# A decoder step with expert retrieval on one Trainium2 core: the second and third block's attention stages and copies are planned at other slots

## Chip, cores, metric

One core of a Trainium2 chip runs the whole kernel in one launch. The metric is the device time of that launch in microseconds (us). The kernel before took 3116.61 us (median of three runs, 3115.0 to 3118.82).

## The reference, cut to what matters

```python
def _mixer(x, mem_k, mem_v, lru_buf, h0, sc_buf, lp):
    proj = jnp.einsum('bsd,de->bse', x, lp['w_in'])
    ...
    y_lru = h * jax.nn.gelu(gate)             # short conv, gated linear scan over time
    y_sc = sc_b * u                           # width-3 conv of sc_c * sc_x
    sc = jnp.einsum('bshd,bmhd->bhsm', qh, mem_k) * (MEM_HD ** -0.5)
    y_mem = jnp.einsum('bhsm,bmhd->bshd', jax.nn.softmax(sc, axis=-1), mem_v)
    y = jnp.concatenate([_rmsnorm(y_lru, ...), _rmsnorm(y_sc, ...), _rmsnorm(y_mem, ...)], axis=-1)
    return jnp.einsum('bse,ed->bsd', y, lp['w_out']), ...

def _peer(x, wq, keys, u_tab, v_tab):         # 8 heads, 128 x 128 product keys, 16384 experts
    qb = (x @ wq).reshape(tokens, 8, 2, 128)
    sk = jnp.einsum('thpd,hpkd->thpk', qb, keys)
    v1, i1 = lax.top_k(sk[:, :, 0], 16)
    v2, i2 = lax.top_k(sk[:, :, 1], 16)
    top_s, ci = lax.top_k((v1[..., :, None] + v2[..., None, :]).reshape(..., 256), 16)
    e = ...                                   # 16 experts for each token and head
    act = jax.nn.gelu(jnp.einsum('td,thkd->thk', x, u_tab[e]))
    return jnp.einsum('thk,thkd->td', softmax(top_s) * act, v_tab[e])
```

The layer is `x1 = LN1(alpha*x + mixer(x))`, `y = LN2(alpha*x1 + peer(x1))`, all in float32, for 1024 prompt tokens and 64 sample tokens, with `D_MODEL` 1024. Each token has 8 heads x 16 experts, and each expert is one row of `u_tab` and one of `v_tab`, 4 KB each.

## The kernel before

**The main loop.** After a prologue that computes the mixer of the first three token tiles, every engine runs a loop over the same 1088 slots (`NSLOT`). Slot n handles one gather, 128 (token, expert) pairs. GpSimd (POOL) issues one indirect DMA (L731) that brings 128 rows of 8 KB, u and v side by side, into `ring[n % 8]`. VectorE (DVE) multiplies the u half by the replicated token rows and sums it (the dot, L1742). ScalarE (ACT) scales a mask by the gate (`gated`, L1299), takes the gelu of the dot (`gel`, L1301) and multiplies them into 32 columns of weights (`wset`, L1306, four buffers). TensorE (PE) multiplies `wset` with the v half and accumulates (the combine, L1056, two instructions, which the profile lists as x4). A ring buffer is free again when its combine is done: POOL's gather n waits on `used`, which is the count of finished combines, until combine(n-8) is through. ACT's wset(n) waits for combine(n-4). On PE combine(n) is written in the loop's step n+1, so that work planned for PE's slot n stands behind combine(n-1), while work planned for DVE's slot n stands behind dot(n), and for ACT's slot n behind wset(n).

**Work between the slots.** The router of coming tiles (top-16 searches L1603 to L1609 and index arithmetic L1622 to L1663 on DVE, an exp on ACT L1265, `select` L1020 on PE, `copy_idx` L1670 on DVE, `copy_gates` L1270 on ACT), the replication of token rows (L1038 on PE, copied by ACT L1277), and the layer norms sit between slots by rules of their own.

**The later blocks.** The tokens' mixer is computed in three blocks (`BLOCKS`) of three tiles each. The second and third (b = 1, 2) are computed in the main loop, and `plan_later_block` writes for every engine a list of entries (slot, block, name, argument) with `put`, counted from `BASE[b]` = 80 and 368. A list is sorted by slot, and each engine works through its own in that order with `stepper` (L316): an entry starts when its slot has come and the one before it has ended. An entry can have several pieces, and after each the next one waits for its pace, half a slot for most on PE (`half`, the projections: four pieces of a projection are spread over two slots) and on DVE (convolution, scan, short conv). So an entry whose predecessor is still being paced stands later than its number. This is the loop of it:

```python
            if state[1] is None:
                if state[0] == len(entries) or entries[state[0]][0] > n:
                    return
                s, b, name, arg = entries[state[0]]
                state[1], state[2] = run(b, name, arg), max(s, n)
            if state[2] > n:
                return
            if next(state[1], "end") == "end":
                state[0], state[1] = state[0] + 1, None
            elif n >= 0:
                state[2] += pace(*entries[state[0]][1:3])
```

**The stages that the change touches.** One round of attention (6 rounds in block 1, 4 and a last one in block 2) is a chain across three engines: scores `as` on PE (L805), maximum `mx` on DVE (L1503, L1505), exponential `ex` on ACT (L1161, with a table load), reciprocal and scaling `nz` on DVE (L1511, L1514), transpose `at` on PE (L816), copy `tc` on ACT (L1170), product with the values `av` on PE (L827), copy `ty` on DVE (L1522). PE's `at` waits for DVE's `nz`, by a semaphore that counts DVE's stages in their order. Other copies by ACT from PE's results are `z` (output products, L1205), `xe` (transposed x1, L1214), `we` (queries, L1230 and L1231) and `lb` (two norms' rows spread over the partitions, PE L955, ACT L1251). Other names of the lists that the text uses: `half` and the projections on PE (L758), the convolution `cv` (L1385, L1389), the state update `re` (L1455 to L1465) and the short convolution `sh` (L1472 to L1494) on DVE, and the tanh and square-root stages of the gates on ACT (L1152 and others), which load tables too.

Of the kernel before, what the change touches and what calls it, by code (L numbers as in the profile page):

```python
# [64 lines left out]
def window(u):  # L65

    t, k = UNIT[u]
    if t == 0:
        return ((None, 0), (None, 0), (34, 15), (49, 15))[k]
    if t == 1:  # L70
        return 64 + 16 * k, 16
    if t == 3:
        return 320 + 16 * k, 16
    return 128 * (t - 1) + 32 * k, 32
# [32 lines left out]
def stored(t):  # L107

    return t in (0, 2, 4, 5)
# [8 lines left out]
def put(eng, step, b, name, arg=0):  # L118
    PLAN[eng].append((step, b, name, arg))


def plan_norm(b, ti, x):

    for half in range(2):
        put("dve", x + half / 2, b, "ls", (ti, half))
    put("dve", x + 1, b, "l1", ti)
    put("act", x + 3, b, "dv", ti)
    for half in range(2):
        put("dve", x + 4 + half / 2, b, "l2", (ti, half))


def plan_later_block(b):

    o = BASE[b]
    put("sp", o - 6, b, "xT")
    put("sp", o + 150, b, "ln")
    for i, (name, c) in enumerate(PROJ[b]):
        put("pe", o + 8 * i, b, "half", (name, c))
        put("pe", o + 8 * i + 4, b, name, c)
        put("act", o + 8 * i + (6 if i < 14 else 7), b, name, c)  # L140
    for c in range(CL):
        x = o + 16 + 24 * c
        put("dve", x + 9, b, "cv", c)
        put("pe", x + 15, b, "gr", c)
        put("act", x + 15, b, "sr", c)
        put("pe", x + 15, b, "gi", c)
        put("act", x + 15, b, "si", c)
        put("act", x + 16, b, "ta", c)
        put("dve", x + 18, b, "ra", c)
        put("dve", x + 20, b, "rc", c)  # L150
        put("act", x + 23, b, "sd", c)
        put("dve", x + 25, b, "re", c)
    put("dve", o + 89, b, "sh", 0)
    put("dve", o + 128, b, "sh", 1)

    def attend(r, x):
        put("dve", x + 1, b, "mx", r)
        put("act", x + 2, b, "ex", r)
        put("dve", x + 3, b, "nz", r)
        put("pe", x + 5, b, "at", r)  # L160
        put("act", x + 6, b, "tc", r)

    for r in range(ROUNDS[b]):
        x = o + 18 + 16 * r
        put("pe", x, b, "as", r)
        attend(r, x)
        put("pe", x + 8, b, "av", r)
        put("dve", x + 9, b, "ty", r)
    x = o + 140
    if b == 2:  # L170
        put("dve", o + 15, b, "q2")
        for i in range(4):
            put("pe", o + 78 + 8 * i, b, "ss", i)
            put("pe", o + 114 + 8 * i, b, "sv", i)
        put("act", o + 104, b, "cs")
        put("pe", o + 106, b, "sr4")
        attend(ROUNDS[b], o + 106)
        put("dve", o + 139, b, "ty", ROUNDS[b])
        x = o + 150
    for g, at, no in ((G_LRU, 116.5, 120), (G_MEM, 118 if b == 1 else 142, 124 if b == 1 else 145), (G_SC, 133, 136)):  # L180
        for k in GROUPS[g][1]:
            put("act", o + int(at) - 1, b, "sq", (k, 1))
        put("pe", o + at, b, "nm", (g, 1))
        put("act", o + int(at) + (3 if g == G_LRU else 2), b, "rm", (g, 1))
        put("dve", o + no, b, "no", (g, 1))
    for half in range(2):
        for kp in range(4):
            put("pe", x + 28 * half + 6 * kp, b, "oq", (half, kp))
        for ti in range(3):
            put("act", x + 28 * half + 24, b, "z", (ti, half))  # L190
    x += 56
    for i in range(4):
        put("pe", x - 2 + i, b, "lb", (1, i))
        put("act", x - 1 + i, b, "lb", (1, i))
    if b == 1:
        for i in range(4):
            at = o + 29 + (0, 2.5, 16, 18.5)[i]
            put("pe", at, b, "lb", (2, i))
            put("act", int(at) + 1, b, "lb", (2, i))
    for ti in range(3):  # L200
        plan_norm(b, ti, x + 6 * ti)
        if stored(3 * b + ti):
            put("sp", x + 6 * ti + 6, b, "s1", ti)
        else:
            put("act", x + 14 if b == 1 else x + 6 * ti + 9, b, "ro", ti)
        for hh in range(2):
            put("pe", x + 6 * ti + 6 + hh, b, "xt", (ti, hh))
            put("act", x + 6 * ti + 7 + hh, b, "xe", (ti, hh))
    plan_queries(b, x + 21, 4)


def plan_queries(b, x, each):

    for side in range(SIDES if b else SIDES // 2):
        put("pe", x + each * side, b, "wq", side)
        put("act", x + each * (side + 1), b, "we", side)

# [150 lines left out]
def build(nc, A, O):  # L370
# [15 lines left out]
    r = Carver(a.arena, 0)  # L386
# [22 lines left out]
    q2 = a.take(CM * SB * 2 * SS).rearrange("p (c b g t) -> p c b g t", c=CM, b=SB, g=2)  # L409
# [157 lines left out]
    def per(u):  # L567
        return 1 if window(u)[1] == 32 else 2

    def piece_step(u, i):  # L570

        return 2 + i // per(u)
# [6 lines left out]

    def sel_step(u):  # L580
        return piece_step(u, P_GATE) + 2

    def last_y(eng, i):

        r0, hp = TILES * P, P // 2
        eng.dma_start(O["y"][r0:r0 + hp, i * HALF:(i + 1) * HALF], x1_half(TILES, 0)[i * hp:(i + 1) * hp, :]).then_inc(st_y, 16)
# [496 lines left out]
    def _(act):  # L1083
# [188 lines left out]
        def copy_rep(g):  # L1272

            act.wait_ge(xr_mm, g + 1)
            if g >= 2:
                act.wait_ge(dots, min(n for n in range(NSLOT) if SLOT[n][4] == g - 1))
            A_(xrep[g % 2], xr, ACT.Copy).then_inc(xr_cp, 1)  # L1277
# [14 lines left out]
        u = 0  # L1292
        for n in range(NSLOT):
            t, c_, m_, h, g, i = SLOT[n]
            if i == min(1, len(GROUPS_OF[g][3]) - 1) and g + 1 < len(GROUPS_OF):
                copy_rep(g + 1)
            col = h * 16 + c_ * 4 + m_
            act.wait_ge(gT_ready, UNIT.index((t, h // 2)) + 1)
            A_(gated[n % SETS][:, :], masks[:, m_, :], ACT.Copy, scale=gT[t % 2][:, col:col + 1]).then_inc(weights, 1)  # L1299
            act.wait_ge(dots, n + 1)  # L1300
            A_(gel[:, n % COLS:n % COLS + 1], acts[:, n % COLS:n % COLS + 1], ACT.Gelu).then_inc(gelus, 1)  # L1301
            act.wait_ge(weights, n + 1)
            act.wait_ge(gelus, n + 1)
            if n >= SETS:
                act.wait_ge(used, n - SETS + 1)
            A_(wset[n % SETS][:, :], gated[n % SETS][:, :], ACT.Copy, scale=gel[:, n % COLS:n % COLS + 1])\  # L1306
                .then_inc(sets, 1)
            if n in AT:
                u = AT[n]
            if u:  # L1310
                at = n - window(u)[0]
                if at == exp_step(u):
                    softmax_exp(u)
                if at == sel_step(u) + 2:
                    copy_gates(u)
            if t >= 1 and n - TILE_END[t - 1] == FINISH + 1:
                dev2(t - 1)
            mix(n)
# [6 lines left out]
    def _(dve):  # L1325
# [408 lines left out]
        u, pieces, closing = 0, iter(()), iter(())  # L1734
        for n in range(NSLOT):
            t, c_, m_, h, g, i = SLOT[n]
            if i == 0:
                dve.wait_ge(xr_cp, g + 1)
            if n >= COLS:
                dve.wait_ge(gelus, n - COLS + 1)  # L1740
            dve.wait_ge(gath[n % RING], 16 * (n // RING + 1))
            V.tensor_tensor_reduce(out=ring[n % RING][:, 0:D], in0=ring[n % RING][:, 0:D], in1=xrep[g % 2], scale=1.0,  # L1742
                                   scalar=0.0, op0=ALU.mult, op1=ALU.add,
                                   accum_out=acts[:, n % COLS:n % COLS + 1]).then_inc(dots, 1)
            if t < TILES and n == SIDE_END[t] + 4:
                residual(t, 0)
            if t >= 1 and n - TILE_END[t - 1] == SECOND:
                closing = finish(t - 1)
                next(closing)
            elif t >= 1 and n - TILE_END[t - 1] >= FINISH:  # L1750
                if n - TILE_END[t - 1] != FINISH + 1:
                    next(closing, None)
            if n in AT:
                u = AT[n]
                pieces = route(u)
            elif u:
                at = n - window(u)[0]
                if at >= 2:
                    for _ in range(per(u)):
                        next(pieces, None)  # L1760
                if at == sel_step(u) + 1:
                    copy_idx(u)
            mix(n)
        for _ in finish(TILES):
# [86 lines left out]
```

## Time and profile before

| what | value |
|---|---|
| median of three runs | 3116.61 us (3115.0 to 3118.82) |
| profiled execution | 3113.92 us, span 3112.1 us |
| PE busy | 2504.1 us, 80% of the span |
| DVE busy | 2146.2 us, 69% |
| ACT busy | 1323.0 us, 43% |
| POOL busy | 1273.2 us, 41% |
| DMA moved | 1236.40 MB, mean 397 GB/s |
| granted TensorE clock, mean | 0.86 |

Busy shares are averages over the span. A share of 80% does not make PE the bound: the table's rows have to be read beside the DMA engines' share in each stretch (windows) and beside who waits for whom (waits). A clock of 0.86 is a mean between two levels, 1.2 and 2.4 GHz: the same instruction takes about twice as long at the lower one.

### The profile page before, as it was taken

To read this page: it belongs to the slowest core of one execution; us is meant where nothing else is said; L and a number is where in the kernel's file an instruction comes from. 1 tells how busy PE (TensorE), PEld (TensorE's weight loads), DVE (VectorE), ACT (ScalarE), POOL (GpSimd) and SP (SyncE) were. 2 spreads that over 40 slices of the span, in tenths; PEclk is the share of its full clock that TensorE was granted. 3 is DMA by queue.
4 is the path that set the end of the run, shared out by engine and by line. 5 is a ranking of instruction groups with operands and counts; after the bars stand their busy time and mean duration, and the time that the engine had idled before them with its cause. 6 is when DMAs were issued, how large, how long until landed. Compare 5 with 4: busy or idle time off the path is not lost. (4 is left out here: it accounts for less than half of the span.)

```text
span 3112.1 us, 35134 instructions
## 1 busy us (share of the span) xinstructions
PE 2504.1 (80%) x10252; PEld 734.7 (24%) x10252; DVE 2146.2 (69%) x4925; ACT 1323.0 (43%) x4059; POOL 1273.2 (41%) x1092
## 2 busy tenths in 40 slices
PE   9989988898887997878867879876676666666776
PEld 5633322222221332223322223311111111110010
DVE  3676779888756477887776686676667666764554
ACT  2354455555435343554543353343333333333333
POOL 0034443444444444444444444444444444444443
PEclk9999999999997998999989879966776677777666
DMA  5489999999999999999999999999999999999997
GB/s 218 135 316 384 411 419 410 378 412 420 420 420 418 420 420 420 412 403 399 419 420 415 420 391 420 420 422 421 421 420 412 416 421 415 418 417 422 416 413 319
DMA packets 184150, 1236.40 MB, mean 397 GB/s; under 512 B 21011, under 2 KB 21267, under 8 KB 44179
## 3 DMA queue, kind: packets, MB, share of 16 engines
q0 software_dynamic: 156672, 1140.92, 89.0%
q1 hardware_dynamic: 27062, 92.58, 7.8%
q8 instruction: 82, 1.34, 0.2%
q14 instruction: 110, 0.90, 0.1%
q10 hardware_dynamic: 224, 0.66, 0.1%
HBM read 1226.91 MB, written 7.17 MB: 397 GB/s over the span
## 5 line engine op out<-in xcount | busy, mean ns | idle before, releaser
L731 POOL DMA_INDIRECT arena<-in_uv,idxT x1088 | 1273.0, 1170 | 1813.7 <-PE ps L1056 1570.2
L1742 DVE CUSTOM_DVE_ANT_0 arena<-arena 128x1024 f32<-128x1024 f32 x1088 | 1327.6, 1224 | 788.5 <-DMA arena<-in_uv,idxT 718.2
L1056 PE MATMUL ps<-arena,wset 128*32 128x512 f32 x4352 | 1372.3, 737 | 578.9 <-ACT wset L1306 570.1
L1301 ACT ACTIVATE gel<-acts 128x1 f32<-128x1 f32 x1088 | 219.0, 201 | 1427.1 <-DVE acts L1742 1422.1
L1056 PEld LDWEIGHTS ps<-arena,wset 128*32 128x32 f32 x4352 | 175.4, 118 | 1484.3 <-ACT wset L1306 1283.9
L1306 ACT ACTIVATE wset<-gated,gel 128x32 f32<-128x32 f32 x1088 | 349.6, 321 | 90.5 <-ACT gel L1301 1.8
L1299 ACT ACTIVATE gated<-arena,gT 128x32 f32<-128x32 f32 x1088 | 334.5, 307 | 0.1
L758 PE MATMUL ps<-arena 128*128 128x384 f32 (+1 forms) x768 | 306.5, 520 | 6.8 <-DMA arena<-in_w_in 6.8
L942 PE MATMUL ps<-arena 128*128 128x384 f32 (+3 forms) x896 | 287.3, 449 | 0.7 <-DVE small L1505 0.7
L1038 PE MATMUL ps<-arena 32*128 32x512 f32 x704 | 241.9, 769 | 1.3 <-ACT arena L1277 0.9
L942 PEld LDWEIGHTS ps<-arena 128*128 128x128 f32 x896 | 146.1, 190 | 199.0 <-issue 153.4
L758 PEld LDWEIGHTS ps<-arena 128*128 128x128 f32 x768 | 136.3, 199 | 230.2 <-issue 181.4
L1277 ACT ACTIVATE arena<-ps 128x1024 f32<-128x1024 f32 x176 | 177.4, 1008 | 27.4 <-PE ps L1038 27.2
L1038 PEld LDWEIGHTS ps<-arena 32*128 32x128 f32 x704 | 61.6, 213 | 152.3 <-issue 141.3
L1301 ACT ACT_TABLE_LOAD x75 | 96.2, 1283 | 1.3
L913 PE MATMUL ps<-arena 128*128 128x512 f32 x160 | 92.8, 663 | 0.0
L1742 DVE DVE_READ_ACCUMULATOR2_ANT acts<- 128x1 f32 x1088 | 89.2, 82 | 0.0
L1603 DVE MAX8 val<-ps 128x8 f32<-128x128 f32 x136 | 40.1, 295 | 10.6 <-PE ps L997 8.6
L1020 PE MATMUL ps<-consts,eg 128*32 128x16 f32 x2176 | 37.2, 192 | 8.8 <-issue 8.1
L890 PE MATMUL ps<-arena 128*128 128x512 f32 x96 | 43.6, 600 | 0.0
L1265 ACT ACT_TABLE_LOAD x33 | 42.3, 1283 | 0.6
L1651 DVE TENSOR_TENSOR arena<-arena,idxf 128x1024 f32<-128x1024 f32 x34 | 41.5, 1221 | 0.4
(189 smaller groups left out, 1555.6 us busy)
## 6 DMA issues: line engine op xcount, KB each, us to landing
arena<-in_wq SPq DMA_DIRECT2D x56, 512.0 KB
arena<-in_w_in SPq DMA_DIRECT2D x47, 512.0 KB
arena<-in_uv,idxT POOLq DMA_INDIRECT x1088
arena<-in_w_outs SPq DMA_DIRECT2D x24, 512.0 KB, 8.5
arena<-in_xT SPq DMA_DIRECT2D x4, 768.0 KB, 9.5
out_y<-arena SPq DMA_DIRECT2D x17, 128.0 KB
arena<-in_wkv SPq DMA_DIRECT2D x1, 2048.0 KB, 15.3
scratch_x<-arena SPq DMA_DIRECT2D x4, 512.0 KB, 3.3
```

What stands on the lines that cost most here:

```text
L731: pool.indirect_dma_start(out=ring[n % RING], out_offset=None, in_=A["uv"], in_offset=bass.IndirectOffsetOnAxis(ap=idxT[t % 2][:, col:col ...
L758: last = mm(out_, w_[:, kk, :], x_[:, kk, :], start=kk == 0, stop=kk == KD - 1)
L890: last = mm(o_, x8(zone2, b)[:, k, ti * P:(ti + 1) * P], w_, start=k == every[0], stop=k == every[-1])
L913: last = mm(bank[MB[ti]], y_, w_[:, k2, :], start=k == 0, stop=k == KD - 1)
L942: last = mm(o_[:, 0:hi - lo], w_[:, k, :], x8(zone2, b)[:, k, lo:hi], start=k == 0, stop=k == KD - 1)
L1038: last = mm(xr[:, hf * HALF:(hf + 1) * HALF], sel_s[lo:lo + 32, m_, :], x1_half(t, hf)[lo:lo + 32, :], start=True, stop=True)
L1056: last = mm(ps[r0:r0 + 32, hf * HALF:(hf + 1) * HALF], wset[n % SETS][:, :], v[:, hf * HALF:(hf + 1) * HALF], start=first, stop=final)
L1277: A_(xrep[g % 2], xr, ACT.Copy).then_inc(xr_cp, 1)
L1299: A_(gated[n % SETS][:, :], masks[:, m_, :], ACT.Copy, scale=gT[t % 2][:, col:col + 1]).then_inc(weights, 1)
L1301: A_(gel[:, n % COLS:n % COLS + 1], acts[:, n % COLS:n % COLS + 1], ACT.Gelu).then_inc(gelus, 1)
L1306: A_(wset[n % SETS][:, :], gated[n % SETS][:, :], ACT.Copy, scale=gel[:, n % COLS:n % COLS + 1])\
L1742: V.tensor_tensor_reduce(out=ring[n % RING][:, 0:D], in0=ring[n % RING][:, 0:D], in1=xrep[g % 2], scale=1.0, scalar=0.0, op0=ALU.mult, op1 ...
```

## The change

The change writes other slot numbers into the plan of blocks 1 and 2. In `attend`, the entries behind the scores move 1 or 2 slots later (`mx` +1 to +2, `ex` +2 to +3, `nz` +3 to +5, `at` +5 to +6, `tc` +6 to +8; with them `av` from +8 to +9 and `ty` from +9 to +11). In block 1 all rounds but the first move by 2 more. `z`, `xe`, `we` and `q2` move one slot later, the four `lb` of block 2, which are planned in block 1, move to other places, and the index and gate copies of a 32-slot router window come one slot later. No arithmetic is changed.

```diff
     def attend(r, x):
-        put("dve", x + 1, b, "mx", r)
-        put("act", x + 2, b, "ex", r)
-        put("dve", x + 3, b, "nz", r)
-        put("pe", x + 5, b, "at", r)
-        put("act", x + 6, b, "tc", r)
+        put("dve", x + 2, b, "mx", r)
+        put("act", x + 3, b, "ex", r)
+        put("dve", x + 5, b, "nz", r)
+        put("pe", x + 6, b, "at", r)
+        put("act", x + 8, b, "tc", r)
 
     for r in range(ROUNDS[b]):
-        x = o + 18 + 16 * r
+        x = o + 18 + 16 * r + (2 if b == 1 and r else 0)
         put("pe", x, b, "as", r)
         attend(r, x)
-        put("pe", x + 8, b, "av", r)
-        put("dve", x + 9, b, "ty", r)
+        put("pe", x + 9, b, "av", r)
+        put("dve", x + 11, b, "ty", r)
...
-        put("dve", o + 15, b, "q2")
+        put("dve", o + 16, b, "q2")
...
-            put("act", x + 28 * half + 24, b, "z", (ti, half))
+            put("act", x + 28 * half + 25, b, "z", (ti, half))
...
-            at = o + 29 + (0, 2.5, 16, 18.5)[i]
+            at = o + (30, 33, 48, 64)[i]
             put("pe", at, b, "lb", (2, i))
-            put("act", int(at) + 1, b, "lb", (2, i))
+            put("act", at + 2, b, "lb", (2, i))
...
-            put("act", x + 6 * ti + 7 + hh, b, "xe", (ti, hh))
+            put("act", x + 6 * ti + 8 + hh, b, "xe", (ti, hh))
...
-        put("act", x + each * (side + 1), b, "we", side)
+        put("act", x + each * (side + 1) + (1 if b else 0), b, "we", side)
...
+    def idx_step(u):
+        return sel_step(u) + (2 if per(u) == 1 else 1)
...
-                if at == sel_step(u) + 2:
+                if at == idx_step(u) + 1:
                     copy_gates(u)
...
-                if at == sel_step(u) + 1:
+                if at == idx_step(u):
                     copy_idx(u)
```

Lines behind the new function stand three higher in the changed kernel (`at` is L819 there, `nz` L1514 and L1517, the dot L1745, the combine L1059).

**DVE, block 1, fifth round (r = 4).** Before, the reciprocal and the scaling of `nz` stand behind dot(166), which is the first row, and ahead of dot(167), the last:

```order
L1742 ISA arena,acts<-arena 128x1024
L1742 ISA acts 128x1
L1603 MAX val<-ps 128x8
L1604 MAX_INDEX idx<-val,ps 128x8
L1605 MATCH_REPLACE arena<-val,ps 128x128
L1511 RECIPROCAL small<-small 128x2
L1514 TENSOR_SCALAR arena<-arena,small 128x256 x2
L1742 ISA arena,acts<-arena 128x1024
```

In the changed kernel they stand behind dot(174), the seventh row from the end, and behind the last piece of the short convolution (L1497 here) and router pieces:

```order
L1606 MAX top<-arena 128x8
L1607 MAX_INDEX ci<-top,arena 128x8
L1608 MATCH_REPLACE arena<-top,arena 128x256
L1392 SCALAR_TENSOR_TENSOR arena<-arena,par 128x384
L1497 TENSOR_TENSOR arena<-arena 128x384
L1745 ISA arena,acts<-arena 128x1024
L1745 ISA acts 128x1
L1611 MAX top<-arena 128x8
L1612 MAX_INDEX ci<-top,arena 128x8
L1514 RECIPROCAL small<-small 128x2
L1517 TENSOR_SCALAR arena<-arena,small 128x256 x2
L1745 ISA arena,acts<-arena 128x1024
```

`nz` moved by eight slots, since the state update and the short convolution, planned ahead of its new number, are still being paced out.

**PE, the same round.** Before, the transposes `at` stand behind combine(166), the row ahead of them:

```order
L1056 MATMUL ps<-arena,wset 32x512 x2
L758 MATMUL ps<-arena 128x384
L1056 MATMUL ps<-arena,wset 32x512 x2
L816 MATMUL ps<-consts,arena 128x128 x4
L1038 MATMUL ps<-arena 128x512 x2
L1056 MATMUL ps<-arena,wset 32x512 x2
```

In the changed kernel they stand behind combine(169) and a piece of a projection, and ahead of combine(170) and combine(171), which are the x4 row:

```order
L1059 MATMUL ps<-arena,wset 32x512 x2
L761 MATMUL ps<-arena 128x384 x2
L1059 MATMUL ps<-arena,wset 32x512 x2
L761 MATMUL ps<-arena 128x384
L819 MATMUL ps<-consts,arena 128x128 x4
L1059 MATMUL ps<-arena,wset 32x512 x4
L761 MATMUL ps<-arena 128x384
```

`at` moved by three slots on PE, `nz` by eight on DVE.

## Rows read from the trace of the kernel before

**Rows 1.** The page, slices and DMA queues: packets, MB, share of the 16 engines.

```profile
DMA  5489999999999999999999999999999999999997
...
q0 software_dynamic: 156672, 1140.92, 89.0%
```

**Rows 2.** Windows of five stretches: engines' busy time, granted clock, DMA share, GB/s.

```profile
540.00:560.00 20.00, 19.13 (x133) 6.69 (x132) 19.10 (x42) 8.60 (x27) 8.08 (x7) 0.99 0.96 358
600.00:620.00 20.00, 15.22 (x104) 5.21 (x101) 16.55 (x34) 14.26 (x32) 6.80 (x6) 0.83 0.84 323
680.00:700.00 20.00, 18.35 (x54) 4.82 (x54) 19.30 (x43) 9.12 (x26) 9.64 (x8) 0.83 1.01 420
1400.00:1420.00 20.00, 19.15 (x121) 6.41 (x122) 15.24 (x39) 11.94 (x39) 8.08 (x7) 0.83 0.88 332
2000.00:3080.00 1080.00, 744.66 (x2700) 126.52 (x2698) 692.70 (x1480) 408.15 (x1394) 474.61 (x426) 0.72 1.01 418
```

**Rows 3.** Waits, the whole span: us in total, times, longest.

```profile
POOL arena L731 <- PE ps L1056: 1570.2, 933, 6.6
```

**Rows 4.** Waits from 380 to 2010 us, of stages that are moved.

```profile
ACT arena L1230 <- PE ps L942: 15.7, 4, 5.3
...
DVE small L1503 <- PE ps L805: 8.7, 3, 3.5
...
DVE arena L1522 <- PE ps L827: 5.7, 2, 3.0
```

**Rows 5.** Timeline of PE, slots 166 to 171: start, us, instruction [idle before <-releaser].

```profile
664.33 0.63 PE L816 MATMUL ps<-consts,arena 128*128 128x128 f32 x4 [0.30 <-DVEq L1367]
...
670.28 1.92 PE L1056 MATMUL ps<-arena,wset 128*32 128x512 f32 x4 [2.07 <-ACT wset L1306]
...
674.38 1.05 PE L1056 MATMUL ps<-arena,wset 128*32 128x512 f32 x4
...
677.23 1.91 PE L1056 MATMUL ps<-arena,wset 128*32 128x512 f32 x8
```

**Rows 6.** Timeline of DVE, slots 166 and 174.

```profile
663.31 0.17 DVE L1511 RECIPROCAL small<-small 128x2 f32<-128x2 f32 x1
663.51 0.62 DVE L1514 TENSOR_SCALAR arena<-arena,small 128x256 f32<-128x256 f32 x2
...
683.98 1.22 DVE L1742 CUSTOM_DVE_ANT_0 arena<-arena 128x1024 f32<-128x1024 f32 x1
...
685.65 0.42 DVE L1609 FIND_INDEX8 ci<-top,arena 128x8 uint32<-128x256 f32 x1
```

**Rows 7.** Timeline of POOL, the issue of gather 178.

```profile
678.56 0.94 POOL L731 DMA_INDIRECT arena<-in_uv,idxT  x1 [1.91 <-PE ps L1056]
```

**Rows 8.** DMA from 614.71 to 678.56 us: 40 slices, queue 0, gathers issued.

```profile
GB/s 21 77 334 354 395 323 390 398 418 405 405 420 427 422 425 426 416 436 411 418 427 417 377 326 343 412 416 421 416 426 426 421 418 411 418 426 416 426 426 411
...
q0 software_dynamic: 3023, 22.07, 86.0%
...
arena<-in_uv,idxT POOLq DMA_INDIRECT x24
```

**Rows 9.** Timeline around PE's slot 122 and DVE's 123.

```profile
543.26 1.05 PE L1056 MATMUL ps<-arena,wset 128*32 128x512 f32 x4
...
544.92 1.22 DVE L1742 CUSTOM_DVE_ANT_0 arena<-arena 128x1024 f32<-128x1024 f32 x1
```

**Rows 10.** Timeline around PE's slot 146 and DVE's 147.

```profile
612.61 0.69 DVE L1503 TENSOR_REDUCE small<-ps 128x2 f32<-128x512 f32 x1 [2.71 <-PE ps L805]
...
614.71 1.93 POOL L731 DMA_INDIRECT arena<-in_uv,idxT  x1 [4.49 <-PE ps L1056]
```

**Rows 11.** Timeline of ACT, table loads in slot 167.

```profile
666.27 1.28 ACT L1152 ACT_TABLE_LOAD   x1
...
668.32 1.28 ACT L1301 ACT_TABLE_LOAD   x1
```

## Prediction

> **What bounds the kernel now.** I read the DMA first, because every slot has to bring its rows from memory. The page's slices show the 16 DMA engines busy at nine tenths or more in nearly every slice after the first few, and queue 0, the gathers, takes 89.0% of their time [rows 1]. The windows say where that is not so: from 2000 us on the share is 1.01 at 418 GB/s for 1080 us, but it falls to 0.96 in 540 to 560 us, to 0.84 in 600 to 620 and to 0.88 in 1400 to 1420 [rows 2]. So the time is the DMA's, and only what makes its queue run dry costs or gives time: the two deep dips leave 0.16 x 20 = 3.2 us and 0.12 x 20 = 2.4 us to be won. Then the waits: POOL waits 1570.2 us for combines, 933 times, at most 6.6 us [rows 3]. That is the ring of eight, and costs nothing as long as gathers issued earlier are still on their way. Last, the waits of the stages that move: DVE's `mx` for the scores 8.7 us, DVE's `ty` 5.7 us, ACT's query copies 15.7 us [rows 4]. These are what distance can remove, and they lie on engines that have slack in most stretches.
>
> **The change, part by part.** Instructions stay the same, except that ACT loads two tables fewer, because in slots 119 and 167 a square root and an attention's exp now stand side by side, without a return to the gelu's table between them; a load is 1.28 us [rows 11]. DMAs and SP's queue are unchanged. What changes is which engine waits for which.
>
> *Round 4 of block 1, the main term.* The order shows PE's `at` behind combine(169), and DVE's `nz`, for which it waits, behind dot(174). That is four slots too early. In the trace of before DVE ends dot(174) at 683.98 + 1.22 = 685.20 and the router piece behind it at 685.65 + 0.42 = 686.07 [rows 6]. DVE is busy 19.30 of 20 us there [rows 2], so it won't come sooner, except by the 0.8 us of `nz` itself (663.31 to 664.13 [rows 6]) that leaves slot 166. `nz` is done at 686.1 to 686.9. Behind `at` on PE stand combine(170) and all that follows, and behind combine(170) stand POOL's gather 178 and ACT's wset(174). `at` takes 0.63 us and a combine 1.05 at the higher clock [rows 5]. PE reaches this place one projection piece after combine(169), which ends at 674.38 + 1.05 = 675.4 [rows 5], so it stands there for some 10 us. In the trace a combine took 1.92 us behind an idle time of 2.07 us [rows 5], so I take the lower clock here, 1.25 and 1.92 us. The Trainium skill's page "TensorE: Matmul & The Clock Gate", Part 1 (the HAM clock gate), says that the lower clock is the default and activity lifts it, and the row agrees. So combine(170) ends between 686.1 + 0.63 + 1.05 = 687.8 and 686.9 + 1.25 + 1.92 = 690.1, and POOL issues gather 178 some 0.4 us later, at 688.2 to 690.5 instead of 678.56 [rows 7]. It is 9.6 to 11.9 us late; I take 11.2, as at the lower clock.
>
> How much of this the queue hides is worked out from its fill. At 614.71 the queue is dry. From then to 678.56 POOL issued 24 gathers [rows 8] of 1140.92 / 1088 = 1.049 MB [rows 1], together 25.2 MB, of which 22.07 MB had moved [rows 8]. 3.1 MB were left, 7.4 to 8.0 us at 390 to 420 GB/s. From this goes the time from an issue to its first bytes: behind the issue at 614.71 the slices (1.6 us each) read 21, 77 and 334 GB/s [rows 8], so bytes flow after about 2.9 us, with 1.93 us of POOL's own [rows 10]; for an issue of 0.94 us [rows 7] about 1.9. The slack is 4.5 to 6.1 us, I take 5.5. The DMA then idles 3.5 us at least and 7.4 at most, and 11.2 - 5.5 = **5.7 us** is my term. Nothing gives it back: the share is at 1.00 or above around it, and the next dip is 700 us later. The Trainium skill's "DMA: Bandwidth & Descriptors", Specifications, gives about 1 us to the first byte of a DMA that GpSimd issues; by that the slack would be 6.7 us and the term 4.5. The slices above say 1.9 or more, and they decide.
>
> *Behind the stall.* combine(170) to combine(174) find their weights nearly ready, and PE works them off. A gather needs 1.049 / 0.42 = 2.5 us. At the lower clock a combine and a projection piece take longer than that, at the higher one less. Between 0 and +2 us; I take +1, the lower clock lasting for a few slots.
>
> *Round 1 of block 1.* By order `at` stands behind combine(121) and `nz` behind dot(123), which ends at 544.92 + 1.22 = 546.1. With 0.8 and 0.63 us combine(122) starts at about 547.6 instead of 543.26 [rows 9], 4.3 us late. The queue is short of gathers here (0.96, 358 GB/s [rows 2]), so it may cost all of 4.3. But 60 us later it runs dry anyway, in a stretch that the compute engines set; what DMA loses at 550 it needn't idle at 612. I take +0.5, bounds 0 and +4.3.
>
> *The dip at 612.* There DVE waits 2.71 us for the scores of round 3, and POOL 4.49 us for the combine behind them [rows 10]. The change moves these scores four slots, but `as` and `mx` of rounds 1 to 5 now stand in the same slot (the +2 puts `as` behind half a projection), so the wait may only move. Bounds -2.7 and 0, I take -1.
>
> *Rounds 2, 3 and 5.* In round 3 `at` is one slot too early again: at most a slot, 2.6 us, behind a queue that holds some gathers, so I take +0.4. In rounds 2 and 5 the order is right; nothing.
>
> *Block 2.* `as` to `mx` grows from one slot to two, which speaks to the dip of 1400 to 1420. But in round 1 ACT's `ex` now stands ahead of the slot in which DVE does `mx`, and ACT waits with its gelus. Bounds -2.4 and +3, I take -0.5.
>
> *Copies.* `z`, `xe`, `we`: ACT's waits shrink, 15.7 us for the largest [rows 4]; POOL waits for combines, not for these, and the DMA covers them. If it did not, they could be worth a few us at most. The index copy comes one slot later, and the gathers that read it are issued some six slots on: nothing, and one slot if that margin were gone.
>
> The sum is 5.7 + 1 + 0.5 - 1 + 0.4 - 0.5 = +6.1 us. The profiled execution took 3113.92 us, so 3120.0 in its terms; the median of before lies 2.7 us above it, which gives **3122.7 us**. A measurement of this kernel can tell about 0.2% (6.2 us) from no change, so the forecast lies on that edge.
>
> **Rivals.** *The ring hides the stall.* If more gathers are in flight than I counted, or DVE comes to `nz` several slots sooner, the queue never runs dry at 690. For it speaks that POOL's longest wait before was 6.6 us with no harm visible [rows 3]; against it, that 3.1 MB can't cover 10 us. The other terms leave +0.4: about 3117.
>
> *Faster.* The waits of DVE for scores go, and the dips at 612 and at 1406 close. This is worth 3.2 + 2.4 = 5.6 us, 3111.0, provided that gather 178 comes no later than the slack of 5.5 us, so `at` by about 681; that is the point which decides, and dot(174) at 683.98 speaks against it.
>
> *All inversions pay.* The first term at 7.4, the clock at 2, round 1 at 4.3, round 3 at 2.6, none absorbed by the dip, and no gain: +16; with the usual part of them about +13, near 3130. For it speaks the thin queue at 550, against it the dip at 612.
>
> **Chances.** The forecast (3118 to 3128) 0.60, the ring hides it 0.14, faster 0.08, all pay 0.18. Of the forecast half lies above +6.2, so slower by over 0.2% has 0.30 + 0.18 = 0.48; faster 0.08 and a little of the second case, 0.09; within 0.2% 0.43. The range is 3113 to 3131: it leaves out most of the faster case and the far end of the last.
>
> **What would show it.** In the profile after: a wait of PE, or of its weight load, in front of `at` (L819) of about 10 us at 676 to 687, a wait of POOL of about 10 us behind it, and a DMA share in 680 to 700 of 0.7 to 0.8 where it was 1.01. Further a wait of about 4 us at 543, the dip of 600 to 620 smaller or displaced, and the windows behind 720 us as before, only later. The prediction is wrong if the DMA share in 680 to 700 stays at 1.0, or if the dips at 612 and 1406 are gone with nothing in their place.

## The result, and the profile after

The changed kernel takes 3129.56 us (median of six runs, 3126.31 to 3133.60), the kernel before, run beside it, 3115.05. The ratio is 1.0048 with a 95% interval of 1.0038 to 1.0058, which is 15.0 us more (11.8 to 18.1). The forecast was slower, +6.1 us, which is less than half of what came. The time lies in the range of 3113 to 3131, but above the 3118 to 3128 that the prediction called its forecast: it is the time of the third rival, near 3130, which had a chance of 0.18.

The page after, its span, the slices and queue 0:

```profile
span 3128.1 us, 35132 instructions
...
DMA  5489999999999999999999999999999999999997
...
q0 software_dynamic: 156672, 1140.92, 88.7%
```

The bytes are the same and queue 0's share is lower than in [rows 1], as its time is spread over a longer span. Windows of the same five stretches and of 620 to 640 us (engines' busy time, granted clock, DMA share, GB/s), against [rows 2]:

```profile
540.00:560.00 20.00, 18.49 (x130) 6.93 (x130) 15.40 (x33) 10.18 (x29) 9.08 (x7) 0.91 0.82 298
600.00:620.00 20.00, 15.04 (x38) 3.35 (x38) 18.68 (x39) 13.50 (x35) 9.49 (x6) 0.80 0.88 343
620.00:640.00 20.00, 16.67 (x112) 5.61 (x110) 11.83 (x26) 11.15 (x27) 8.14 (x7) 0.86 0.93 363
680.00:700.00 20.00, 11.61 (x31) 3.68 (x30) 14.29 (x40) 3.71 (x15) 4.75 (x5) 0.65 0.69 272
1400.00:1420.00 20.00, 17.47 (x52) 5.21 (x50) 19.43 (x45) 12.54 (x31) 11.85 (x7) 0.82 1.00 399
2000.00:3080.00 1080.00, 750.96 (x2722) 130.24 (x2718) 698.58 (x1503) 407.04 (x1394) 471.53 (x426) 0.72 1.01 418
```

Behind 2000 us nothing has changed: 1.01 at 418 GB/s, which I take as the share of a queue that never runs dry. The loss stands earlier. From 680 to 700 us the share fell from 1.01 to 0.69, from 540 to 560 from 0.96 to 0.82. The dip at 600 to 620 is 0.88 instead of 0.84 and reaches on into the next window (0.93), and that at 1400 to 1420 is gone (1.00). The kernel before had 1.00 in 620 to 640:

```profile
620.00:640.00 20.00, 19.56 (x73) 5.98 (x71) 16.92 (x35) 11.01 (x34) 11.20 (x10) 1.00 1.00 401
```

PE's timeline at round 4 of block 1, where [rows 5] stood (start, us, instruction, idle before and what ended it):

```profile
682.91 1.43 PE L1059 MATMUL ps<-arena,wset 128*32 128x512 f32 x4
684.27 0.91 PE L761 MATMUL ps<-arena 128*128 128x384 f32 x2
693.58 1.09 PE L819 MATMUL ps<-consts,arena 128*128 128x128 f32 x4 [8.39 <-DVEq L1370]
694.60 3.27 PE L1059 MATMUL ps<-arena,wset 128*32 128x512 f32 x8
...
698.64 1.05 PE L1059 MATMUL ps<-arena,wset 128*32 128x512 f32 x4
```

The projection piece in front of `at` ends at 684.27 + 0.91 = 685.2, and PE stands until 693.58. The two combines behind take 3.27 us, together, where they took 1.91, and at 698.64 a combine takes 1.05 again. DVE's timeline for the same moments, where [rows 6] stood:

```profile
690.32 1.22 DVE L1745 CUSTOM_DVE_ANT_0 arena<-arena 128x1024 f32<-128x1024 f32 x1
...
692.76 0.62 DVE L1517 TENSOR_SCALAR arena<-arena,small 128x256 f32<-128x256 f32 x2
```

dot(174) starts at 690.32, and `nz` ends at 692.76 + 0.62 = 693.4, just ahead of `at`. POOL's timeline, the issue of gather 178, where [rows 7] stood:

```profile
696.80 0.93 POOL L734 DMA_INDIRECT arena<-in_uv,idxT  x1 [11.24 <-PE ps L1059]
```

POOL waits 11.24 us in front of gather 178; before it waited 1.91. Windows of 2 us there show what the DMA does (columns as above):

```profile
690.00:692.00 2.00, 0.00 (x0) 0.00 (x0) 1.97 (x6) 0.00 (x0) 0.00 (x0) 0.50 0.87 360
692.00:694.00 2.00, 0.42 (x2) 0.45 (x3) 1.56 (x6) 0.00 (x0) 0.00 (x0) 0.50 0.15 61
694.00:696.00 2.00, 2.00 (x8) 0.64 (x8) 1.15 (x5) 1.21 (x5) 0.00 (x0) 0.50 0.04 8
696.00:698.00 2.00, 2.00 (x7) 0.39 (x4) 0.00 (x0) 0.63 (x4) 0.93 (x1) 0.66 0.00 0
698.00:700.00 2.00, 2.00 (x7) 0.53 (x7) 0.00 (x0) 0.00 (x0) 0.96 (x2) 1.00 0.81 184
```

PE's granted clock is 0.50, the lower level, from 690 to 696 while it stands and works off `at` and two combines, and 1.00 from 698 on. The DMA idles 0.13 + 0.85 + 0.96 + 1.00 + 0.19 of 2 us, 6.3 us in all.

Waits of moved stages from 380 to 2010 us (us in total, times, longest), to set against [rows 4]:

```profile
ACT arena L1173 <- PE ps L819: 20.7, 6, 9.4
DVE arena L1525 <- PE ps L830: 20.2, 5, 8.9
DVE small L1506 <- PE ps L808: 16.2, 4, 8.3
...
PE ps L819 <- DVEq L1370: 10.6, 3, 8.4
...
ACT arena L1233 <- PE ps L945: 7.1, 3, 4.0
```

Only the query copies wait less (7.1 instead of 15.7 us). DVE's `mx` waits 16.2 us for the scores instead of 8.7, DVE's `ty` 20.2 instead of 5.7, and ACT's `tc` 20.7 for `at`, where the view of before shows no such wait. The stages stand further apart in the plan's numbers and wait longer. A part of that is the stall in front of `at`: in e1 below, which has no such stall, `ty` waits 8.3 us and `tc` 12.0, but `mx` still 17.0.

### The profile page after: what moved, and what is told of

The parts are those of the page before. It is cut to its first block, busy times and chain, and to the rows that moved or that the text cites. A ratio compares the mean times of both kernels' runs of the same rounds, so it can differ in the third digit from the quotient of the medians.

```text
span 3128.1 us, 35132 instructions
## 1 busy us (share of the span) xinstructions
PE 2516.0 (80%) x10252; PEld 737.6 (24%) x10252; DVE 2146.0 (69%) x4925; ACT 1318.8 (42%) x4057; POOL 1275.6 (41%) x1092
## 4 chain that ended last, share of the span: by engine, by line
issue 27%; POOL 19%; DMA 6%; PE 3%; DVE 1%; POOLq 0%; ACT 0%; DVEq 0%; ACTq 0%
POOL arena L734 19%; DMA arena<-in_uv,idxT 6%; PE ps L1059 1%; DVE arena L1745 1%; PE ps L1041 0%; PE ps L1000 0%; POOLq L726 0%; PE ps L958 0%; ACT wset L1309 0%; PE ps L1005 0%; PE ps L863 0%; ACT gel L1304 0%; DVE arena L1550 0%; PE ps L875 0%; DVE arena L1683 0%
## 5 line engine op out<-in xcount | busy, mean ns | idle before, releaser
L1745 DVE CUSTOM_DVE_ANT_0 arena<-arena 128x1024 f32<-128x1024 f32 x1088 | 1327.5, 1224 | 779.0 <-DMA arena<-in_uv,idxT 723.1
L1059 PE MATMUL ps<-arena,wset 128*32 128x512 f32 x4352 | 1379.7, 741 | 579.4 <-ACT wset L1309 576.9
L1059 PEld LDWEIGHTS ps<-arena,wset 128*32 128x32 f32 x4352 | 173.6, 118 | 1479.0 <-ACT wset L1309 1293.6
L945 PEld LDWEIGHTS ps<-arena 128*128 128x128 f32 x896 | 146.5, 191 | 200.9 <-issue 153.2
L761 PEld LDWEIGHTS ps<-arena 128*128 128x128 f32 x768 | 137.0, 200 | 233.2 <-issue 184.3
L1745 DVE DVE_READ_ACCUMULATOR2_ANT acts<- 128x1 f32 x1088 | 89.2, 82 | 0.0
L1000 PEld LDWEIGHTS ps<-arena 128*128 128x128 f32 x248 | 36.6, 226 | 28.0 <-issue 23.6
L1000 PE MATMUL ps<-arena 128*128 128x128 f32 x248 | 43.1, 327 | 0.0
```

The costliest lines, as they stand in the source:

```text
L761: last = mm(out_, w_[:, kk, :], x_[:, kk, :], start=kk == 0, stop=kk == KD - 1)
L945: last = mm(o_[:, 0:hi - lo], w_[:, k, :], x8(zone2, b)[:, k, lo:hi], start=k == 0, stop=k == KD - 1)
L1000: last = mm(scores[u][si][:, si * NK:(si + 1) * NK], q_of(t, k)[:, si * P:(si + 1) * P], keysT[:, a_:a_ + NK], start=True, stop=True)
L1059: last = mm(ps[r0:r0 + 32, hf * HALF:(hf + 1) * HALF], wset[n % SETS][:, :], v[:, hf * HALF:(hf + 1) * HALF], start=first, stop=final)
```

## Experiments

Each ratio is to the kernel before, run on the same chip. Three theories were set against each other. A: PE stands in front of `at` until a DVE stage behind it in the order is done, and the queue runs dry. B: ACT's square root and exp now stand in one slot (119, 167), and the two table loads hold the weights. C: block 2 and the copies cost.

| kernel | ratio to before | 95% interval |
|---|---|---|
| the change | 1.0048 | 1.0038 to 1.0058 |
| e1, `nz` first | 1.0009 | 0.9999 to 1.0018 |
| e2, `ex` apart | 1.0062 | 1.0048 to 1.0075 |
| e3, both | 1.0012 | 1.0003 to 1.0021 |
| e4, block 1 back | 1.0017 | 1.0008 to 1.0026 |
| e5, round 4 inverted alone | 1.0034 | 1.0022 to 1.0046 |
| e6, round 4 by two slots | 1.0020 | 1.0011 to 1.0029 |
| e7, block 1's rounds alone | 1.0002 | 0.9992 to 1.0011 |
| e8, copies alone | 0.9997 | 0.9988 to 1.0006 |
| e9, rounds 1 and 3 inverted | 1.0017 | 1.0008 to 1.0026 |
| e10, block 2's rounds alone | 1.0005 | 0.9996 to 1.0014 |
| e11, `lb` alone | 1.0003 | 0.9994 to 1.0012 |
| e12, scores early | 0.9996 | 0.9987 to 1.0005 |

### e1: the order of one stage

```diff
-        put("dve", x + 5, b, "nz", r)
+        put("dve", x + (4.5 if b == 1 else 5), b, "nz", r)
```

> The changed kernel with one number altered: in block 1 DVE's nz is planned at x + 4.5 instead of x + 5, so that it comes ahead of the convolution, scan and short-convolution pieces planned at the same slot; by order nz then stands in slots 121, 153 and 169 instead of 123, 155 and 174, one slot ahead of PE's at in every round. Theory A (PE stands in front of at until nz is done, and the DMA queue runs dry behind it): the waits of PE for DVE in front of at, 1.5 and 8.4 us, go, the DMA share of 680 to 700 us comes back from 0.69 to about 1.0, and the time falls from 3129.6 by 10 to 12 us to 3118 to 3120. Theory B (ACT's two table switches side by side in slots 119 and 167 hold the weights 4.4 us, and the queue is emptied there): this edit leaves them, the time stays at 3125 or more. Theory C (the loss lies in block 2 and the copies): 3127 or more.

3118.15 us, 1.0009. Half a slot in one stage's number takes back 0.39%, some 12 us. PE's waits for DVE in front of `at` are gone from the waits, and the windows read:

```profile
540.00:560.00 20.00, 19.99 (x140) 7.57 (x136) 17.78 (x37) 12.15 (x36) 7.99 (x8) 0.94 0.91 339
680.00:700.00 20.00, 17.20 (x68) 5.43 (x64) 19.29 (x47) 10.13 (x30) 11.59 (x8) 1.00 1.02 420
```

At 680 to 700 the share is 1.02. The wait that theory B blames is still there, just ahead of this window:

```profile
675.80 1.92 PE L1059 MATMUL ps<-arena,wset 128*32 128x512 f32 x4 [4.40 <-ACT wset L1309]
```

Theory A holds, B and C fall as the main cause.

### e2 and e3: the table loads

```diff
-        put("act", x + 3, b, "ex", r)
+        put("act", x + (4 if b == 1 and r in (1, 4) else 3), b, "ex", r)
```

e2 is this on the changed kernel:

> The changed kernel with ACT's ex of rounds 1 and 4 of block 1 one slot later (120 and 168), apart from the square roots of slots 119 and 167; PE's at still stands ahead of its nz. Theory A: 3127 to 3131, PE still waits 8 us in front of at. Theory B: the 4.4 us waits of PE for the weights at slots 119 and 167 fall to about 2, and the time falls by 4 us or more, to 3125.5 or less.

e3 has it together with the edit of e1:

> The changed kernel with both edits: nz at x + 4.5 in block 1, and ex of rounds 1 and 4 one slot later. Theory A: as the first of these kernels, 3118 to 3120, the second edit worth less than 2 us. Theory B: 3 us or more below the first of these kernels. If both have a part, it adds up here: 3115 to 3117.

e2 takes 3135.12 us, e3 3119.75. PE's timeline of e2 in round 1:

```profile
539.37 1.05 PE L1059 MATMUL ps<-arena,wset 128*32 128x512 f32 x4 [2.07 <-ACT wset L1309]
...
544.74 1.88 PE L1059 MATMUL ps<-arena,wset 128*32 128x512 f32 x4 [2.83 <-ACT wset L1309]
...
550.56 0.63 PE L819 MATMUL ps<-consts,arena 128*128 128x128 f32 x4 [2.35 <-DVEq L1370]
```

The wait for the weights fell to 2.07 us as B wanted (it was 4.40 in the changed kernel), but the next combine now waits 2.83 us for its weights, and `at` 2.35 us instead of 1.51. In all PE stands 7.25 us at these three places instead of 5.91, the share of the window is lower (0.66 instead of 0.82), and round 4's wait in front of `at` is 9.7 us instead of 8.4 (waits, 380 to 2010 us):

```profile
540.00:560.00 20.00, 14.81 (x99) 4.39 (x98) 16.00 (x31) 12.52 (x31) 5.61 (x5) 0.74 0.66 236
```

```profile
PE ps L819 <- DVEq L1370: 13.0, 3, 9.7
```

So the time did not fall; it lies above what either theory had forecast. With the order mended the edit changes nothing that can be measured (1.0012 beside 1.0009). The bunched loads are not the cause.

### e4: block 1's rounds as before

```diff
+    mx, ex, nz, at_, tc, av, ty = (1, 2, 3, 5, 6, 8, 9) if b == 1 else (2, 3, 5, 6, 8, 9, 11)
...
-        x = o + 18 + 16 * r + (2 if b == 1 and r else 0)
+        x = o + 18 + 16 * r
```

> The changed kernel with block 1's attention rounds planned as before (numbers +1, +2, +3, +5, +6, +8, +9, no shift by 2); block 2's rounds, z, xe, we, q2, lb and the index and gate copies stay as changed. Theories A and B: block 1 is the place, so the time is 3114 to 3118, what is left being block 2's late dry spell near 1850 us (about 2 us). Theory C: 3125 or more.

3120.24 us, 1.0017: two thirds of the loss go with block 1's rounds, but some 5 us (2.5 to 8.1) stay, more than was expected. The later kernels look for them.

### e5 and e6: round 4 alone, and how much the queue hides

On e1, with round 4's `nz` back behind the short convolution:

```diff
-        put("dve", x + (4.5 if b == 1 else 5), b, "nz", r)
+        put("dve", x + (4.5 if b == 1 and r != 4 else 5), b, "nz", r)
```

> The first of these kernels (nz at x + 4.5 in block 1) with round 4's nz back at x + 5, so that this one round is in the wrong order again by four slots and no other. Theory A: PE stands 8 us or more in front of round 4's at, POOL issues gather 178 some 11 us late, of which the gathers in flight hide 5.5, and the time is 6 to 9 us above the first kernel's 3118.2: 3124 to 3127. If most of the loss of the change lay in rounds 1 and 3, 3119 to 3121.

e6 adds to e5 that PE's `at` of round 4 comes later:

```diff
+        put("pe", x + (7.5 if b == 1 and r == 4 else 6), b, "at", r)
+        put("act", x + (9 if b == 1 and r == 4 else 8), b, "tc", r)
...
+        put("pe", x + (11 if b == 1 and r == 4 else 9), b, "av", r)
+        put("dve", x + (13 if b == 1 and r == 4 else 11), b, "ty", r)
```

> The same with round 4's at at x + 7.5 (and tc, av, ty behind it, at +9, +11, +13), so that PE's at stands behind combine(171), two slots ahead of nz instead of four. PE still stands some 5 to 7 us. If only what exceeds the gathers in flight costs (theory A: two more gathers, 5 us more of transfer, are issued before PE stands), the DMA queue stays filled and the time is that of the first kernel, 3117 to 3120. If any stall of PE costs its length, it is 4 to 7 us above: 3122 to 3125.

e5 takes 3127.13 us, 1.0034: this one round costs 0.25% over e1, 7.8 us, and the two intervals do not overlap. Its wait in front of `at` (waits, 380 to 2010 us), and its window:

```profile
PE ps L819 <- DVEq L1370: 9.2, 1, 9.2
```

```profile
680.00:700.00 20.00, 10.78 (x31) 3.43 (x29) 14.03 (x40) 3.79 (x16) 5.21 (x4) 0.71 0.72 286
```

e6 takes 3120.97 us, 1.0020. The same two views:

```profile
PE ps L819 <- DVEq L1370: 7.3, 1, 7.3
```

```profile
680.00:700.00 20.00, 12.75 (x47) 4.41 (x46) 17.80 (x45) 4.19 (x17) 7.61 (x6) 0.82 0.86 344
```

PE stands 9.2 us in e5 and 7.3 in e6, 1.9 us less, and the cost over e1 falls from 7.8 to 3.4 us. The share of the window rises from 0.72 to 0.86, so the DMA idles some 2.8 us less. Both fall by more than the stall, and two more gathers are under way in e6 when it begins; this fits a stall that costs its length less what is in flight, though `tc`, `av` and `ty` were moved as well. Whether anything of the cost is left in e6 the time can't tell for sure, as the intervals of e6 and e1 overlap; the share, 0.86 beside e1's 1.02, says that the cover is not yet full. The result lies between the two theories' numbers.

### e9: rounds 1 and 3 inverted, round 4 mended

```diff
-        put("dve", x + 5, b, "nz", r)
+        put("dve", x + (4.5 if b == 1 and r == 4 else 5), b, "nz", r)
```

> The changed kernel with nz at x + 4.5 in round 4 of block 1 alone, so that rounds 1 and 3 stay in the wrong order by one slot each. If the parts add up, what is left of 15 us without round 4's 8 is some 7: a ratio of about 1.0023 to the kernel before. If a one-slot inversion is hidden by the queue, the ratio is that of the kernel with all rounds mended, 1.0009.

3120.07 us, 1.0017; 0.08% above e1, 2.5 us, with intervals that overlap. The windows show where it would be:

```profile
540.00:560.00 20.00, 18.18 (x124) 6.20 (x126) 15.40 (x30) 10.91 (x30) 7.11 (x6) 0.88 0.80 286
680.00:700.00 20.00, 18.21 (x69) 5.62 (x68) 19.29 (x47) 10.12 (x30) 12.26 (x8) 0.97 1.01 419
```

540 to 560 us has a share of 0.80, where e1 has 0.91 and the kernel before 0.96, and 680 to 700 is full. So the one-slot inversion of round 1 does empty the queue there by 2 us more than e1 does. But from 600 to 640 e9 (the first two lines) idles less than e1 (the last two):

```profile
600.00:620.00 20.00, 16.01 (x115) 4.99 (x116) 19.22 (x41) 13.21 (x33) 12.31 (x7) 0.91 0.96 367
620.00:640.00 20.00, 15.97 (x72) 5.14 (x62) 14.98 (x32) 12.23 (x30) 7.69 (x7) 0.91 0.99 403
```

```profile
600.00:620.00 20.00, 15.64 (x38) 3.72 (x36) 17.44 (x36) 13.95 (x33) 9.99 (x6) 0.76 0.85 320
620.00:640.00 20.00, 16.67 (x117) 6.04 (x118) 13.16 (x29) 10.03 (x26) 6.91 (x7) 0.90 0.98 383
```

That is 0.05 of 20 us, 1.0 us, in e9 and 0.17, 3.4 us, in e1: in these two executions the 2 us are given back. What the inversion of rounds 1 and 3 costs stays open.

### e7, e8, e10, e11: the parts one at a time, on the kernel before

e7 gives block 1's rounds the numbers of e1, all else as before:

```diff
+    mx, ex, nz, at_, tc, av, ty = (2, 3, 4.5, 6, 8, 9, 11) if b == 1 else (1, 2, 3, 5, 6, 8, 9)
...
+        x = o + 18 + 16 * r + (2 if b == 1 and r else 0)
```

> The kernel before with block 1's attention rounds alone moved, as in the first of these kernels (right order, nz at x + 4.5); block 2, the copies, lb and the index copies as before. The kernel with block 1 put back stood 5 us above the one before and the first kernel 3 us: if the moved rounds themselves gain, as that difference suggests, 3111 to 3113; if they do nothing, 3114 to 3115.

e8 has only the copies of the change's diff (`q2`, `z`, `xe`, `we`, `idx_step` in both places):

> The kernel before with only z, xe, we, q2 and the index and gate copies a slot later; attention and lb as before. Prediction's view: waits of ACT go that nothing waited for, 3113.5 to 3116. If the copies are what kept the kernel with block 1 put back 5 us above, 3118 to 3120.

e10 has only block 2's rounds:

```diff
+    mx, ex, nz, at_, tc, av, ty = (2, 3, 5, 6, 8, 9, 11) if b == 2 else (1, 2, 3, 5, 6, 8, 9)
```

> The kernel before with block 2's attention rounds alone moved (+2, +3, +5, +6, +8, +9, +11). The kernel with block 1 put back (block 2, copies and lb changed) stood at 1.0017 and the copies alone at 0.9997, so block 2 and lb share some 5 us. If it is block 2 (ACT's ex ahead of the slot of DVE's mx in rounds 1 and 4, a drier queue at 1850 us): 1.0010 to 1.0018. If it is lb: 0.9995 to 1.0005.

e11 has only `lb`:

```diff
-            at = o + 29 + (0, 2.5, 16, 18.5)[i]
+            at = o + (30, 33, 48, 64)[i]
             put("pe", at, b, "lb", (2, i))
-            put("act", int(at) + 1, b, "lb", (2, i))
+            put("act", at + 2, b, "lb", (2, i))
```

> The kernel before with the four lb of block 2 alone at their new places. The last of them stands on PE in slot 146, behind half a projection, and ACT waits for it in its own slot 146; round 3's scores, which write the same bank, stand behind it. If lb is what costs: a dry spell at 612 us longer than before's 3.4 us by about 2, ratio 1.0008 to 1.0015. If not: 0.9995 to 1.0005.

They take 3116.27, 3115.12, 3116.23 and 3115.49 us; none of the four intervals excludes 1. The moved rounds gain nothing, and no single one of block 2, copies and `lb` explains e4's 5 us. Block 2 and `lb` add to 0.08%, with half of e4's size in each one's uncertainty. Whether what is left is a sum of small parts or an effect of two parts together stays open. One window of e8, in which the attention stages stand at their places of before:

```profile
600.00:620.00 20.00, 18.35 (x114) 5.27 (x114) 18.19 (x41) 14.76 (x34) 8.22 (x8) 0.83 1.00 410
```

The dip at 600 to 620 of [rows 2] (0.84) is closed, and the kernel is not measurably faster. That the copies closed it is not shown. e10 has the plan of before up to block 2's first round, in slot 386 at some 1265 us, and its windows read:

```profile
600.00:620.00 20.00, 17.05 (x111) 4.57 (x110) 18.47 (x37) 13.53 (x30) 8.72 (x7) 0.83 1.01 415
620.00:640.00 20.00, 17.46 (x67) 5.56 (x66) 17.84 (x39) 13.36 (x40) 8.00 (x8) 1.00 1.00 400
```

With the same plan the dip is there in one execution (0.84) and missing in another (1.01). A single such dip, up to 3.4 us in one window, is no property of the plan that one execution could show.

### e12: distance without a later stage

```diff
-        put("pe", x, b, "as", r)
+        put("pe", x - (3 if r >= (3, 1)[b - 1] else 0), b, "as", r)
```

> The kernel before with PE's scores as planned three slots earlier in rounds 3 to 5 of block 1 and 1 to 3 of block 2, everything behind them in its old place: distance between as and mx without a later mx. If the waits of DVE for the scores (2.7 us at 612, 2.4 us at 1404) make the dips in which the DMA idles 3.4 and 2.4 us, the dips shrink and the ratio is 0.998 to 0.9992. If the dips come from what stands before them in the slot, 0.9995 to 1.0005.

3114.91 us, 0.9996. The wait of `mx` from 380 to 2010 us, and the two windows:

```profile
DVE small L1503 <- PE ps L805: 3.5, 1, 3.5
```

```profile
600.00:620.00 20.00, 16.59 (x114) 5.19 (x114) 19.00 (x40) 15.78 (x36) 8.24 (x8) 0.91 0.98 385
1400.00:1420.00 20.00, 17.05 (x120) 5.39 (x120) 15.38 (x39) 12.61 (x42) 9.09 (x8) 0.91 0.99 376
```

DVE waits 3.5 us for the scores instead of 8.7 [rows 4], and the dips are 0.98 and 0.99 instead of 0.84 and 0.88 [rows 2]. What was wanted of the trace came, and the time did not follow: the interval reaches from 4.0 us less to 1.6 us more. At 612 the trace shows little, since e10 has no dip there either; at 1400 to 1420 the kernels that leave block 2's rounds alone, e7, e8 and e11, keep it (0.87, 0.90, 0.92), so there the early scores did close it. No kernel here is shown to beat the one before.

## Why the prediction was right, and where its size was off

**The range.** The direction and the main term were right. That the time lies in the range is in part luck: the upper end, 3131, was there for the third rival, and 15.0 us on the 3116.61 from which the prediction counted would be 3131.6; the kernel before, run again, had a median of 3115.05.

**The bound.** That only a dry DMA queue costs time held: the stretch behind 2000 us is the same in both kernels, and the large loss is where the share fell.

**Round 4.** The mechanism was the predicted one, shown by e1 and e5. PE stood 8.39 us, at the lower clock behind it, and POOL 11.24 us. The forecast for PE was some 10; it is less, since PE came there 9 us later than before and DVE only 6. The DMA idled 6.3 us where the term said 5.7, between 3.5 and 7.4. By time the round costs 7.8 us (e5 over e1), the two terms of the forecast, 5.7 for the stall and 1 for what follows it, make 6.7. From 700 to 720 the share is 0.97, so 0.03 to 0.04 of 20 us, 0.6 to 0.8, are lost behind the stall, near the +1 taken for it, but not for the reason given: the granted clock is 1.00 again from 698 on.

```profile
700.00:720.00 20.00, 18.02 (x128) 5.95 (x126) 14.87 (x28) 9.83 (x29) 12.99 (x9) 1.00 0.97 389
```

Behind the issue of gather 178 at 696.80 no byte moves up to 698 (0 GB/s in the window), for 1.2 us. The Trainium skill's page "DMA: Bandwidth & Descriptors", Specifications, gives about 1 us to the first byte of such a DMA; the trace shows more, and the prediction's estimate by that figure, 4.5 us, is further from the 6.3 than the term from the row.

**Rounds 1 and 3.** Forecast +0.5 and +0.4; e9 over e1 gives 2.5 us, not resolved, and the change over e5 0.14%, 4.4 us, not resolved either. The step that failed is "what DMA loses at 550 it needn't idle at 612", taken as sure: in the changed kernel the share at 540 to 560 fell by 0.14, 2.8 us, and the dip at 612 did not shrink by it (0.12 + 0.07 of 20 us from 600 to 640, 3.8 us, beside 3.2 before). In e9 beside e1 it did. What the step relied on, a dip that is always there, isn't given: e10 runs through the same plan without it. The wait in front of `at` in round 1 was 1.51 us, not 4. A likely reason is that PE had lost time already behind the table loads of slot 119, a wait of which the forecast for this round said nothing; combine(122) starts at 547.2, close to the 547.6 of the forecast:

```profile
533.56 1.28 ACT L1164 ACT_TABLE_LOAD   x1
...
538.06 1.92 PE L1059 MATMUL ps<-arena,wset 128*32 128x512 f32 x4 [4.40 <-ACT wset L1309]
...
546.65 0.63 PE L819 MATMUL ps<-consts,arena 128*128 128x128 f32 x4 [1.51 <-DVEq L1370]
```

**The dip at 612.** Forecast -1. Whether there was anything to win stays open, as e10 has no dip with the plan of before. In the changed kernel two stages wait there longer. Timelines of PE, ACT and DVE:

```profile
614.45 2.07 PE L958 MATMUL ps<-arena,consts 1*128 1x512 f32 x2
...
616.55 0.60 ACT L1254 ACTIVATE arena<-ps 128x512 f32<-128x512 f32 x1 [4.40 <-PE ps L958]
...
627.82 0.69 DVE L1506 TENSOR_REDUCE small<-ps 128x2 f32<-128x512 f32 x1 [8.29 <-PE ps L808]
```

`lb`, which I had not priced at all, stands on PE in slot 146, behind half a projection, and ACT waits 4.40 us for it in its own slot 146. Four slots on, `as` and `mx` stand in the same slot, and DVE waits 8.29 us, where it waited 2.71 [rows 10]. "The wait may only move" was the right reading of the order. That these waits hold the dip open is not shown: `lb` alone costs nothing measurable (e11), and the moved rounds alone neither (e7).

**Block 2 and the copies.** Forecast -0.5 and 0. The copies alone are 0.9997, so hidden as forecast. The dip at 1400 is gone as hoped, but e1, in which block 1's order is right, is still 2.8 us above the kernel before (-0.3 to 5.6), so no gain is shown.

**The sum.** Round 4's 7.8 us is near its term of 6.7. The other 7 us are the small terms, whose sum I had put at -0.6: most were taken near the kind end of their bounds, round 1's on the ground that a dip nearby would pay for it. By e1 some 12 of the 15 us are the order of `nz`, of which e5 gives 7.8 to round 4, so some 4.4 are left for rounds 1 and 3, whose terms were 0.9; the last 2.8 are e1's own. Neither of the two is clear of the noise, and which small term costs what stays open. A case in which most of them pay was the third rival, at +13, and the measured 15.0 lies nearer to it than to the forecast.

## What to carry to other kernels

Distance between a stage and its reader is counted in the order of each engine's instructions, not in a plan's numbers: an entry that queues behind a paced one can land after its reader, and half a number put it right. An in-order engine that waits for a stage which comes later on another engine stalls everything that it feeds. The price is about the stall less what the transfers in flight cover, and a thin queue hides little: 9.2 us of standing cost 7.8 here. A dip seen in one execution is not a sum from which other terms can be paid; another execution of the same plan may not have it.

## What the runs showed that was not expected

Dips of the DMA share come and go. The one at 612 us is missing in e10 (1.01 instead of 0.84), whose plan is the same there, and so its absence in the kernels with the copies alone (1.00) and the early scores (0.98) says little; neither was measurably faster. And two stages moved further apart in the plan waited more: `mx` 16.2 instead of 8.7 us, `ty` 20.2 instead of 5.7. In e7, which moves block 1's rounds alone and has no stall in front of `at`, they wait 14.1 and 11.9 us, at 1.0002: waits that cost nothing measurable.
